# Heads' decays spread by DMA, 144 columns from the down projection on, result in three pieces

**Profiler page.** How to read it: one execution, slowest core, us unless ns; L and a number is a source line. 1 busy time by engine, 2 the same in 40 slices (tenths; PEclk the granted TensorE clock), 3 DMA queues, 4 the chain that set the end, 5 groups by cost and what they waited for, 6 DMA issues and landing times.

```text
span 759.6 us, 13964 instructions; the slowest of 8 cores (756.0 to 759.6 us)
## 1 busy us (share of the span) xinstructions
PE 747.5 (98%) x5638; PEld 737.4 (97%) x5638; DVE 417.1 (55%) x911; ACT 258.2 (34%) x459; POOL 156.5 (21%) x248
## 2 busy tenths in 40 slices
PE   8998999999999999999999999999999999999996
PEld 8998999999999999999999999999899999999995
DVE  4244873356978788788766113246622455553126
ACT  3232243456343333423334153355600333331033
POOL 1000200022433424324212015162000022220000
PEclk9999999999999999999999999999999999999999
DMA  8999882101010110101137656665678699877862
GB/s 243 326 316 311 247 266 69 32 29 57 29 57 28 33 52 28 56 29 29 56 109 220 183 178 196 196 227 185 202 226 241 208 321 322 272 257 249 275 182 119
DMA packets 37072, 126.48 MB, mean 167 GB/s; under 512 B 4368, under 2 KB 5520, under 8 KB 36880
## 3 DMA queue, kind: packets, MB, share of 16 engines
q1 hardware_dynamic: 36432, 123.82, 52.0%
q10 hardware_dynamic: 576, 1.76, 0.7%
HBM read 122.45 MB, written 3.12 MB: 165 GB/s over the span
## 4 chain that ended last, share of the span: by engine, by line
PE 91%; DMA 3%; DVE 3%; ACT 2%; issue 1%; SPq 0%; DVEq 0%; ACTq 0%
PE PS L625 49%; PE PS L594 30%; PE PS L725 3%; DMA w_raw<-in_w 3%; PE PS L716 2%; PE PS L644 1%; PE PS L651 1%; PE PS L833 1%; DVE conv L1304 1%; PE PS L830 1%; PE PS L820 0%; PE PS L759 0%; PE PS L798 0%; PE PS L797 0%; ACT pgt L946 0%
## 5 line engine op out<-in xcount | busy, mean ns | idle before, releaser
L625 PE MATMUL PS<-nf,w_raw 128*128 128x146 f32 (+3 forms) x1280 | 171.4, 293 | 2.0 <-DMA w_raw<-in_w 1.9
L625 PEld LDWEIGHTS PS<-nf,w_raw 128*128 128x128 f32 x1280 | 166.6, 190 | 3.4 <-issue 2.8
L594 PE MATMUL PS<-p_hi,w_hi 128*128 128x348 f32 x504 | 110.9, 328 | 0.0
L1154 POOL COPY pre<-tab 128x3 f32<-128x3 f32 x24 | 71.4, 2979 | 170.1 <-DVE conv L1304 125.5
L625 PE MATMUL PS<-gh,w_raw 128*128 128x146 f32 x832 | 104.1, 287 | 0.0
L625 PEld LDWEIGHTS PS<-gh,w_raw 128*128 128x128 f32 x832 | 103.9, 190 | 0.0
L594 PE MATMUL PS<-p_lo,w_hi 128*128 128x348 f32 x480 | 102.8, 323 | 0.0
L594 PE MATMUL PS<-p_hi,w_lo 128*128 128x348 f32 x480 | 102.5, 322 | 0.0
L1304 DVE SCALAR_TENSOR_TENSOR conv<-pre,tab,conv 128x522 f32<-128x522 f32 (+1 forms) x132 | 86.9, 722 | 5.6 <-ACT conv L1024 4.6
L594 PEld LDWEIGHTS PS<-p_hi,w_hi 128*128 128x128 f32 x504 | 83.8, 189 | 0.0
L594 PEld LDWEIGHTS PS<-p_lo,w_hi 128*128 128x128 f32 x480 | 81.7, 189 | 0.0
(11 more groups left out here) (271 smaller groups left out, 880.5 us busy)
## 6 DMA issues: line engine op xcount, KB each, us to landing
w_raw<-in_w SPq DMA_DIRECT2D x212, 512.0 KB, 5.1
xp<-in_xp SPq DMA_DIRECT2D x8, 449.0 KB, 15.4
w_raw<-in_w SPq DMA_DIRECT2D x8, 384.0 KB, 4.0
h_str<-in_hs ACTq DMA_DIRECT2D x1, 1024.0 KB, 7.1
out_ssm<-h_str SPq DMA_DIRECT2D x4, 256.0 KB, 5.5
w_raw<-in_w SPq DMA_DIRECT2D x8, 128.0 KB, 2.2
out_ssm<-h_win SPq DMA_DIRECT2D x4, 256.0 KB, 8.7
h_res<-in_xw SPq DMA_DIRECT2D x2, 352.0 KB, 4.8
```

Source lines behind the costliest of these rows:

```text
L594: last = pe.matmul(slot_p(n)[:, c, :], w, chunk(t, k, W, c * WC, (c + 1) * WC), start=k == 0 and z == 0, stop=k == KD - 1 and z == len(pai ...
L625: last = pe.matmul(slot(n), w_raw[q % NR][:, kk * P:(kk + 1) * P], operand(n, k), start=k == 0, stop=k == nk_all - 1)
L1154: pool.tensor_copy(pre[ci % 2][:, 0:XH], tab[:, TAB["st_xbc"] + ch * XH:TAB["st_xbc"] + (ch + 1) * XH]).then_inc(S("pre_st"), 1)
```

**Old kernel.**

| | before |
|---|---|
| median of 3 runs | 780.51 us (760.87 to 875.61) |
| profiled execution, its own time | 761.37 us |
| span of the profiled execution | 759.6 us, slowest of 8 cores (756.0 to 759.6) |
| PE busy | 747.5 us, 98% of the span |
| DVE, ACT, POOL busy | 55%, 34%, 21% |
| share of PE in the chain that ended last | 91% |
| DMA moved | 126.48 MB in 37,072 packets, 4,368 of them under 512 B |

**Computes.**

```
n = rmsnorm(h, g_mix); gates, three branches = n @ w_in
# branch b: state space scan, 32 heads of 64 channels, state 128, 4 groups
acs  = cumsum(dt * a)                               # running decay of each head
y    = (C B^T * exp(acs_l - acs_s)) @ (x * dt)      # within the block
     + (C @ h_in^T) * exp(acs)                      # from the incoming state, scaled per head and token
h    = h + (g_a*y_a + g_b*y_b + g_c*y_c) @ w_o
up   = causal_dwconv(rmsnorm(h, g_ffn) @ w_up, state_ff, ff_conv_w) + ff_conv_b
h    = h + (silu(u_a) * u_b) @ w_down               # the down projection, 2816 -> 1024
h    = h + (p @ w_ple_proj) * sigmoid(rmsnorm(h, g_ple) @ w_ple_gate)
y    = rmsnorm(h, g_final)
```

**Change tried.**

- The running sums of all 32 heads are formed as 32 rows by two matmuls, and their exponentials are written to a scratch in DRAM (32 x 146 floats). Four DMAs on SyncE's queue read each row back 64 times into the tiles that the matmuls of `S_e0h` and `S_e1h` and two exponentials filled. The small block's operand is in rows of 18 floats (72 bytes), the main block's of 128 (512 bytes).
- From the down projection on the two tokens of NEAR are left out: MO = 144 columns, in buffers of their own. Two instructions instead of one skip them in `ff_mul` and in the evacuation of `dn`.
- The last small projection is the last unit of all; VectorE reads it from PSUM.
- The result is scaled and written in pieces of 3, 3 and 2 blocks instead of 4 and 4; the last is scaled by GpSimd, the second written by ScalarE's queue.

```diff
-    u += [("pp", m, [2]) for m in range(KD // 2, KD)]
+    u += [("pp", m, [2]) for m in range(KD // 2, KD - 1)]
     u += [("pg", m, [8]) for m in range(KD)]
+    u += [("pp", KD - 1, [2])]
...
-            place(n, 0, ("gate", m))
+            place(n, int(m == KD - 1), ("gate", m))
...
-    (("S_x0",), 9), (("S_e0h", 0), 11), (("S_e0h", 1), 13),
+    (("S_x0",), 9), (("S_er",), 11),
...
-    (("S_r1", 0), 31), (("S_e1h", 0), 32), (("S_e1h", 1), 33), (("S_e1",), 33), (("S_x1",), 35),
+    (("S_r1", 0), 31), (("S_x1",), 35),
...
+Y_PIECES = ((0, 3), (3, 6), (6, 8))
...
+            def heads_of(hh, lo, hi):
+                rows = scratch[:, lo:hi].rearrange("(j r) n -> r j n", r=2)[hh]
+                return rows.unsqueeze(0).to_broadcast([64, XJ, hi - lo])
...
+                if q == FIRST_TILE[U_POST + 18]:
+                    sp.wait_ge(S("e_row"), 1)
+                    sp.dma_start(scratch, e_row[0:HEADS, :]).then_inc(S("e_out"), 16)
+                if q == FIRST_TILE[U_POST + 20]:
+                    sp.wait_ge(S("e_out"), 16)
+                    for hh in range(2):
+                        sp.dma_start(by_head(e_small[64 * hh:64 * hh + 64, :], XJ), heads_of(hh, 0, SM)).then_inc(S("e0_in"), 16)
+                if q == FIRST_TILE[U_POST + 34]:
+                    sp.wait_ge(S("m0_y"), 1)
+                    sp.wait_ge(S("xr_hi"), 1)
+                    for hh in range(2):
+                        sp.dma_start(by_head(e_main[64 * hh:64 * hh + 64, :], XJ), heads_of(hh, SM, SM + P)).then_inc(S("e1_in"), 16)
...
-                elif kind == "S_e0h":
+                elif kind == "S_er":
                     pe.wait_ge(S("xdt0"), 1)
-                    per_head(SM, c_("tri0", SM, SM), 0, lambda j: PS[:, 4, j * SM:(j + 1) * SM], arg[0])
+                    pe.matmul(PS[0:HEADS, 4, 0:SM], da_tok[0:SM, 0:HEADS], c_("tri0", SM, SM), start=True, stop=True)
+                    pe.matmul(PS[0:HEADS, 4, SM:SM + P], da_tok[:, HEADS:2 * HEADS], c_("tri", P), start=True, stop=True).then_inc(S("er_ps"), 1)
...
-                elif kind == "S_e1h":
-                    part, = arg
-                    pe.wait_ge(S("hs_new"), 1)
-                    last = per_head(P, c_("tri", P), 1, lambda j: PS[:, 4 + j // 4, (j % 4) * P:(j % 4 + 1) * P], part)
...
+                elif kind == "S_er":
+                    act.wait_ge(S("er_ps"), 1)
+                    A_(e_row[0:HEADS, :], PS[0:HEADS, 4, 0:SM + P], ACT.Exp).then_inc(S("e_row"), 1)
...
-                    A_(e_small[:, :], PS[:, 4, 0:XJ * SM], ACT.Exp)
...
-                elif kind == "S_e1":
-                    act.wait_ge(S("e1_ps"), 1)
-                    A_(e_main[:, :], flat(4, 4), ACT.Exp).then_inc(S("e1_act"), 1)
...
+                elif kind == "final":
+                    pool.wait_ge(S("rstd_y"), 1)
+                    result(TT, 2).then_inc(S("y_done2"), 1)
...
+                    elif what == "dn":
+                        wait_unit(ve, n)
+                        TT(chunk(h_out, m, MO, 0, TS), h_m(m)[:, 0:TS], ps[:, 0:TS], ALU.add)
+                        TT(chunk(h_out, m, MO, TS), h_m(m)[:, SM:M], ps[:, TS:MO], ALU.add).then_inc(S("evac_dve"), 1)
...
-                    TT(chunk(u_op, m, M), fa[m % 2][:, :], fa[2 + m % 2][:, :], ALU.mult).then_inc(S("u_op"), 1)
+                    a, b = fa[m % 2], fa[2 + m % 2]
+                    TT(chunk(u_op, m, MO, 0, TS), a[:, 0:TS], b[:, 0:TS], ALU.mult)
+                    TT(chunk(u_op, m, MO, TS), a[:, SM:M], b[:, SM:M], ALU.mult).then_inc(S("u_op"), 1)
...
-                    for b in range(2):
-                        TT(by_head(y_out[:, 4 * b * M:(4 * b + 4) * M], 4), by_head(hgf[:, 4 * b * M:(4 * b + 4) * M], 4),
-                           rstd[:, 0:M].unsqueeze(1).to_broadcast([P, 4, M]), ALU.mult).then_inc(S("y_done"), 1)
+                    for piece in (0, 1):
+                        result(TT, piece).then_inc(S(f"y_done{piece}"), 1)
```

More of the change, by code:

```diff
@@ L37 @@
 NM = NEAR + MAIN
+MO = TS + MAIN
 PRE = TP - MAIN
@@ L148, in evac_engine @@
         return "dve" if late(n) else "act"
+    if n == NU - 1:
+        return "dve"
     return "act" if kind in ("C", "sc_c", "z", "ga", "gc", "gb", "pp") else "dve"
@@ L253, in make_schedule @@
         if kind == "pg":
-            place(n, 0, ("gate", m))
+            place(n, int(m == KD - 1), ("gate", m))
             place(n, 1, ("h_sq", kind, m))
     for step, o in ((("XH", XJ - 2), 2), (("ln_sum", 0), 2), (("ln_mean",), 3), (("XT", XJ + GROUPS - 1), 4), (("XH", XJ - 1), 5),
-                    (("ln_sum", 1), 5), (("ln_var",), 6), (("S_b",), 7), (("S_x0",), 9), (("S_e0h", 0), 11), (("S_e0h", 1), 13),
+                    (("ln_sum", 1), 5), (("ln_var",), 6), (("S_b",), 7), (("S_x0",), 9), (("S_er",), 11),
                     (("S_e0",), 15), (("S_m0a",), 17), (("S_xr",), 20), (("S_m0h", 0), 19), (("S_m0h", 1), 21), *((("S_m0c", p), (12, 14, 16, 18, 20, 22, 23, 24)[p]) for p in range(8)),
@@ L260, in make_schedule @@
                     (("S_hhg",), 27), (("S_hh",), 27), (("S_hsg",), 30), (("S_hs",), 30),
-                    (("S_r1", 0), 31), (("S_e1h", 0), 32), (("S_e1h", 1), 33), (("S_e1",), 33), (("S_x1",), 35), (("S_da", 0), 37),
+                    (("S_r1", 0), 31), (("S_x1",), 35), (("S_da", 0), 37),
                     (("S_r1", 1), 33), (("S_da", 1), 39), (("S_r1", 2), 37), (("S_db", 0), 40), (("S_da", 2), 42), (("S_r1", 3), 39),
                     (("S_g2", 0), 42), (("S_db", 1), 43), (("S_gs", 0), 43), (("S_da", 3), 45), (("S_g2", 1), 45), (("S_db", 2), 46),
-                    (("S_gs", 1), 46), (("S_gn", 0), 47), (("S_db", 3), 48), (("S_go", 0), 48), (("S_gn", 1), 48), (("S_g2", 2), 48),
-                    (("S_gs", 2), 49), (("S_go", 1), 50), (("S_g2", 3), 50), (("S_gn", 2), 51), (("S_gs", 3), 51), (("S_go", 2), 52),
+                    (("S_gs", 1), 46), (("S_gn", 0), 47), (("S_db", 3), 48), (("S_gn", 1), 48), (("S_g2", 2), 48),
+                    (("S_gs", 2), 49), (("S_go", 0), 49), (("S_g2", 3), 50), (("S_go", 1), 50), (("S_gn", 2), 51), (("S_gs", 3), 51), (("S_go", 2), 52),
                     (("S_gn", 3), 53), (("S_go", 3), 54), (("S_hm",), 55)):
@@ L307, in do, with build @@
         self.wait()
-def build(nc, A, O):
+def build(nc, A, O, scratch):
     with ExitStack() as ctx:
@@ L401, in build @@
         e_small, ea = take("e_small", XJ * SM), take("ea", 3 * HEADS)
+        e_row = take("e_row", SM + P)
         dec0, dec1 = take("dec0", HEADS), take("dec1", HEADS)
@@ L409, in build @@
         top[0] = behind
-        u_op, gh = take("u_op", FK * M), take("gh", KD * M)
+        u_op, gh, h_out = take("u_op", FK * MO), take("gh", KD * M), take("h_out", KD * MO)
         fb = [take(f"fb{b}", FFW) for b in range(4)]
         fa = [take(f"fa{b}", M) for b in range(4)]
[L413 to L417, removed]
+        sq_h, pp_s = take("sq_h", KD * M), take("pp_s", KD * MO)
+        pgt = [take(f"pgt{b}", MO) for b in range(4)]
+        hgf = take("hgf", KD * MO)
+        y_out = at("y_out", KD * MO, where["zs"])
+        p_in = at("p_in", 2 * MO, where["ys"])
         assert top[0] <= nc.sbuf_usable_end
@@ L433, in h_m, with norm_cols @@
             return chunk(h_res, k, T, FAR)
+        def norm_cols(i):
+            return M if i == 0 else MO
         def by_head(ap, n):
@@ L446, in width @@
             kind = UNITS[n][0]
-            return T if kind in ("cfg", "cfa") else CW if kind == "C" else SX if kind in ("sc_c", "sc_h") else M
+            return T if kind in ("cfg", "cfa") else CW if kind == "C" else SX if kind in ("sc_c", "sc_h") else MO if kind in ("dn", "pp", "pg") else M
         def bank(n):
@@ L505, in operand @@
                 return chunk(nf, k, T, FAR - SH)
-            if kind in ("ya", "yc", "yb", "wo", "dn", "pp"):
-                return chunk({"ya": ya_op, "yc": yc_op, "yb": yb_op, "wo": wo_op, "dn": u_op, "pp": p_in}[kind], k, M)
-            if kind in ("ua", "ub", "pg"):
+            if kind in ("ya", "yc", "yb", "wo"):
+                return chunk({"ya": ya_op, "yc": yc_op, "yb": yb_op, "wo": wo_op}[kind], k, M)
+            if kind in ("dn", "pp", "pg"):
+                return chunk({"dn": u_op, "pp": p_in, "pg": gh}[kind], k, MO)
+            if kind in ("ua", "ub"):
                 return chunk(gh, k, M)
@@ L523, in sg_user, with result @@
             return (user[order[i - 1]], KD - 2 + m) if i else None
+        def result(multiply, piece):
+            lo, hi = Y_PIECES[piece]
+            return multiply(by_head(y_out[:, lo * MO:hi * MO], hi - lo), by_head(hgf[:, lo * MO:hi * MO], hi - lo),
+                            rstd[:, 0:MO].unsqueeze(1).to_broadcast([P, hi - lo, MO]), ALU.mult)
         ST_PS, ST_OUT = "stat_ps", "stat_out"
@@ L561, in _ @@
             sp.dma_start(O["st"][:, :], states[:, :]).then_inc(S("out_st"), 16)
-            for b in range(2):
-                sp.wait_ge(S("y_done"), b + 1)
```

(94 more changed lines are left out.)

1 line of the change is left out of this document (added).

**Effect.** Run time went up by 1.4%.

| | us, slowest core | ratio to the kernel before |
|---|---|---|
| before, 6 runs | 760.87, 762.10, 780.51, 780.88, 781.02, 875.61; median 780.69 | |
| changed, 6 runs | 771.62 to 772.99 and once 856.01; median 772.75 | 1.0144, 95% interval [1.01, 1.0188] |
| changed, second measurement, 5 runs | median 751.19 | 0.9884 [0.9868, 0.9901] |
| changed, third measurement, 4 runs | median 750.97 | 0.989 [0.987, 0.991] |

The ratio of 1.0144 sets executions of the changed kernel in which some or all cores ran at a reduced TensorE clock (772.25 and 772.67 us, two beyond the six of the table) against the two shortest of the kernel before (760.87, 762.10), because none of the eight executions of the changed kernel in that measurement had the full clock on all cores. The forecast was 754 us, range 750 to 772, a gain.

The account below looks back on a forecast made before the run. The prediction took TensorE, busy 98% of the span, to bound the kernel where the change acts. Its terms summed to 7.3 us off 760.87, so 753.6; it forecast 754 us, range 750 to 772.

Parts of the forecast that it names:

- Decays by two matmuls and DMAs: On TensorE, two matmuls of about 0.4 us replace small matmuls filling 2.2 and 3.9 us; about 5.6 us go.
- 144 columns instead of 146 from the down projection on: 256 matmuls at 1.7 ns a column save 0.85 us at most, less if the weight load is the floor.
- The small projection behind the last gate: At the end, one small projection hides behind the last gate's sigmoid, saving 0.3 to 0.5 us.
- Three pieces of the result, the last computed on GpSimd: At the end, the last transfer starts some 0.3 us sooner and is smaller: 0.5 us, estimated.
- The rival, 4,096 short packets that hold up the weights: Weights' queue: TensorE waits some 11 us twice, kernel takes 775 us; slower by over 2% was given 0.06.

**Why the prediction was wrong.**

**The clock, which the prediction did not have among its terms.** It took its gains off 760.87 us, the lowest of three known times whose median was 780.51, and so assumed the full clock on every core. That step failed. It let the range end at 772 us because one known time lay 2.6% above the lowest; but two of the three lay at least that high, so by what was known such an execution was no rarity, and 2.6% on 754 us is already 773.6. The main cause of the measured 772.75 us is a low granted TensorE clock on the cores that set the time, in the profiled execution 0.81 from about 69.5 to 228.7 us. Over the eight executions with known cores, 38 cores had a mean clock between 0.95 and 0.97 and took 768.4 to 771.2 us; 22 had 0.99 or more and took 747.3 to 751.3 us, in the very same executions (the other four cores had 0.84 to 0.87 and took 834 to 854 us). The kernel before had times of 780.5 to 781.0 us in three of its six runs; 772.5 to 780.9 is again 0.989. That these three had the same low clock is inferred from their times, as the clocks of their cores are not known. The ratio of 1.0144 between the two kernels in the first measurement thus comes from the clock and not from the change: it sets executions of the changed kernel with a low clock against the two of the kernel before without it. The same changed kernel took 751.19 and 750.97 us in two later measurements, 9.0 and 8.3 us less than the one before beside it; the forecast's 754 us was 3 us above that. That it came so near is in part luck: its gain of 7.3 us lacks 0.9 us that came from elsewhere and some 0.3 to 0.7 us of the decays, and counts 0.5 us for the pieces of the result, which cost 0.26 us instead.

**Decays by two matmuls and DMAs, forecast 5.6 us.** Right in kind, slightly small: with the small matmuls put back alone the kernel took 757.50 us instead of 751.19, 6.3 us; between the traces of one core it is 5.9. The small matmuls' own time was counted, but not the 0.1 to 0.2 us by which each of their four blocks lengthened the units behind it, some 0.6 us in all. They are 64 and not 128: the forecast counted records, of which each float32 matmul leaves two. It read their busy time, so the count did not change the sum.

**144 columns instead of 146 from the down projection on, at most 0.85 us.** Right, at its upper end: the 352 records of the down projection fell from 44.0 to 43.3 us, and the 64 gate matmuls from about 16.0 (64 times the 250 ns of 146 columns) to 15.8, together 0.9. The weight load was not the floor.

**The small projection behind the last gate, 0.3 to 0.5 us.** Right in kind, slightly small: the stretch from the end of the down projection to the last matmul shrank by 0.76 us, of which some 0.2 are columns. The forecast read 0.66 us as the time of two units; four records are two matmuls, and these are one unit of contraction 256. Three such units in a row took 1.66 us before the change, so one was worth about 0.55 us.

**Three pieces of the result, the last computed on GpSimd, 0.5 us.** Wrong in sign: the end, from the last matmul on, grew by 0.26 us. The forecast gave GpSimd's work a price of nothing on VectorE. VectorE's second piece took 1195 ns beside GpSimd's, the first, of the same size, 608. The Trainium skill, "SBUF — State Buffer", section "SBUF: two separate sides", gives a mechanism: a VectorE instruction with two SBUF inputs and a GpSimd instruction that reads SBUF share a port pair, and the later one blocks until the first is done. The trace agrees with it roughly: GpSimd ended at 744.13 us (742.92 + 1.21) and VectorE 0.46 us later (742.87 + 1.72 = 744.59), somewhat less than the 0.6 us that a piece took alone. No run took GpSimd's piece away, so this is read from the trace and not shown by experiment.

**Not forecast: 0.9 us ahead of the down projection.** The scan's output is normed in four groups, whose squares VectorE adds up and TensorE sums over the channels. TensorE's one wait for VectorE there, 0.4 us before, is gone, and its sum matmuls take 2.6 us instead of 2.8. With the small matmuls of the decays put back alone the wait was gone too and the sums took 2.6 us, so the decays are not what did it. The schedule also moves the first group's last scaling one unit later; that this move did it was not tried:

```diff
-    (("S_db", 3), 48), (("S_go", 0), 48), (("S_gn", 1), 48), (("S_g2", 2), 48),
+    (("S_db", 3), 48), (("S_gn", 1), 48), (("S_g2", 2), 48), (("S_gs", 2), 49), (("S_go", 0), 49),
```

**The rival, 4,096 short packets that hold up the weights, 775 us.** It did not happen, though 772.75 us looks like it. At the mean time of a packet on the weights' queue, each of the two spreads (2,048 packets) would have held the weights for 22 us; the transfers landed in 7 to 10 us in the median, and with zeros as weights, where no core had a low clock, the changed kernel took 751.19 us against 759.81.

**What stays open.** Why cores with a mean clock of 0.955 to 0.959 and some 770 us were in all 8 executions of the changed kernel in the first measurement, and in none of the 34 of both kernels in the later two (one pair of cores came near, 772.9 and 772.5 us at 0.960), is not known; a difference between chips fits, but was not isolated, and which chip the first measurement ran on is not known. Nor is it excluded that the change makes falls likelier: at the later measurements 3 of 9 executions of the changed kernel had one and 5 of 25 of the kernel before. In the stretch where the profiled clock fell, ahead of 418 us, the two programs have the same instructions in the same order.

**What to carry to other kernels.**

Ahead of any ledger of instructions, look at the granted clock and the span of every core: one pair of cores at a lower clock sets the time of all eight, and here it was worth 21 us where the change was worth 8 to 9. When the known times of a kernel lie in two heaps, a forecast has to say which heap it is made from, and what the time is if the next runs fall in the other. A block of small matmuls between full ones cost its own time and 0.1 to 0.2 us on the unit behind it, so count both. And dividing the last elementwise step between VectorE and GpSimd, both reading two tiles from SBUF, gained nothing here: 1.72 us of VectorE for six blocks where it had scaled all eight in 1.45.

**What the runs showed of the hardware.**

- The reduced clock came by pairs of cores (0 and 1, 2 and 3, and so on), not by whole dies: in one execution 768.4 and 769.8 us on cores 0 and 1, 749.9 and 748.1 us on cores 2 and 3. In the profiled execution it lasted 159 us (from 69.5 to 228.7) and then went back to 1.00 while TensorE was busy without a pause.
- At 0.81 of the clock a core fell behind by less than the clock's ratio: over the 159 us it lost 21 us, where 19% would be 30. What it lost depended on the form. From 80 to 220 us on core 2, 64 records of 146 columns took 10.3 us at 0.81 and 8.6 us at full clock, 20% more; a record of 348 columns took 0.238 us (37.1 over 156) against 0.216 (40.9 over 189), 10% more:

```profile
L631 PE MATMUL PS<-p_hi,w_lo 128*128 128x348 f32 x156 | 37.1, 352 | 0.0
...
L662 PE MATMUL PS<-nf,w_raw 128*128 128x146 f32 x64 | 10.3, 324 | 0.0
```

```profile
L631 PE MATMUL PS<-p_hi,w_lo 128*128 128x348 f32 x189 | 40.9, 325 | 0.0
...
L662 PE MATMUL PS<-nf,w_raw 128*128 128x146 f32 x64 | 8.6, 288 | 0.0
```

- With all weights zero no core's mean clock was below 0.993 in 18 executions, and a kernel took the same time as with real data at full clock (759.81 and 759.97 us before the change, 751.19 and 751.08 after).
- DMAs that write 72-byte and 512-byte runs into 64 partitions landed in 6.9 and 9.9 us (1,024 packets each) beside a stream of weights, and TensorE waited for no weights behind them.
